# One 512-column product for the high and low parts of the activation in 24 feature units

**Trace summary.** The page is one execution under the profiler, slowest core; times in us unless marked ns, Lnnn a source line. Parts: engine busy times, 40 slices in busy tenths (PEclk is TensorE's granted clock), DMA queues, the critical chain, the costliest instruction groups (busy, mean ns, idle before and its releaser), DMA issues.

```text
span 2979.4 us, 41369 instructions
## 1 busy us (share of the span) xinstructions
PE 2936.6 (99%) x16792; PEld 2576.8 (86%) x16792; DVE 1935.5 (65%) x2265; ACT 1649.1 (55%) x1957; POOL 109.9 (4%) x87
## 2 busy tenths in 40 slices
PE   8999999999899999999999999999999999999998
PEld 8989988998777777777999988888899999888886
DVE  6767544544598988898676764555656677555554
ACT  6544444435487777777555544544445654444453
POOL 2222000000000000000000000000000000000000
PEclk9999999999899999999999999999999999999999
DMA  7545566645498989899555555555564545555553
GB/s 265 184 138 170 188 220 226 211 155 170 130 350 313 355 316 347 322 343 324 196 170 184 170 171 190 176 170 183 179 205 142 195 159 184 186 181 180 174 197 127
DMA packets 275545, 629.35 MB, mean 211 GB/s; under 512 B 18681, under 2 KB 28450, under 8 KB 258082
## 3 DMA queue, kind: packets, MB, share of 16 engines
q1 hardware_dynamic: 273890, 621.51, 60.7%
q10 hardware_dynamic: 1184, 4.20, 0.3%
q0 software_dynamic: 288, 1.05, 0.1%
HBM read 619.38 MB, written 7.34 MB: 210 GB/s over the span
## 4 chain that ended last, share of the span: by engine, by line
PE 82%; DVE 6%; issue 5%; ACT 4%; DMA 1%; SPq 0%; POOL 0%; ACTq 0%; POOLq 0%; DVEq 0%
PE pairs L646 17%; PE pairs L648 17%; PE pairs L647 17%; PE pairs L656 8%; PE pairs L658 7%; PE pairs L660 7%; DVE w_lo L1967 3%; PE misc L1118 2%; ACT w_hi L1369 2%; PE misc L805 1%; PE misc L1048 1%; PE misc L1004 1%; ACT scratch L1782 1%; DVE scratch L2648 1%; DMA raw<-in_w_down_dram 0%
## 5 line engine op out<-in xcount | busy, mean ns | idle before, releaser
L1967 DVE TENSOR_TENSOR w_lo<-raw,w_hi 128x1024 fp32r<-128x1024 f32 x1136 | 1386.4, 1242 | 851.9 <-ACT w_hi L1369 844.3
L1369 ACT ACTIVATE w_hi<-raw 128x1024 fp32r<-128x1024 f32 x1136 | 1182.7, 1059 | 940.7 <-PE pairs L648 581.5
L646 PE MATMUL pairs<-w_hi,a_hi 128*128 128x512 f32 x1664 | 659.1, 396 | 9.8 <-DVE w_lo L1967 7.1
L648 PE MATMUL pairs<-w_hi,a_lo 128*128 128x512 f32 x1664 | 649.1, 390 | 0.0
L647 PE MATMUL pairs<-w_lo,a_hi 128*128 128x512 f32 x1664 | 648.9, 390 | 0.0
L656 PE MATMUL pairs<-a_hi,w_hi 128*128 128x256 f32 x1920 | 551.1, 287 | 5.3 <-DVE w_lo L1967 5.3
L658 PE MATMUL pairs<-a_lo,w_hi 128*128 128x256 f32 x1920 | 544.1, 283 | 0.0
L660 PE MATMUL pairs<-a_hi,w_lo 128*128 128x256 f32 x1920 | 543.9, 283 | 0.0
L646 PEld LDWEIGHTS pairs<-w_hi,a_hi 128*128 128x128 f32 x1664 | 313.1, 188 | 82.9 <-DVE w_lo L1967 14.5
L656 PEld LDWEIGHTS pairs<-a_hi,w_hi 128*128 128x128 f32 x1920 | 369.1, 192 | 10.0 <-DVE w_lo L1967 6.9
L648 PEld LDWEIGHTS pairs<-w_hi,a_lo 128*128 128x128 f32 x1664 | 312.9, 188 | 66.3
(11 more groups left out here) (358 smaller groups left out, 2284.1 us busy)
## 6 DMA issues: line engine op xcount, KB each, us to landing
raw<-in_w_in_dram SPq DMA_DIRECT2D x232, 1024.0 KB, 5.1
raw<-in_w_out_dram SPq DMA_DIRECT2D x80, 1024.0 KB, 5.1
raw<-in_w_gate_dram SPq DMA_DIRECT2D x64, 1024.0 KB, 5.4
raw<-in_w_up_dram SPq DMA_DIRECT2D x64, 1024.0 KB, 5.7
raw<-in_w_down_dram SPq DMA_DIRECT2D x64, 1024.0 KB, 6.2
raw<-in_xattn_wk_dram SPq DMA_DIRECT2D x16, 1024.0 KB, 5.1
raw<-in_xattn_wv_dram SPq DMA_DIRECT2D x16, 1024.0 KB, 5.0
raw<-in_xattn_wq_dram SPq DMA_DIRECT2D x16, 1024.0 KB, 5.2
```

What stands on the lines that cost most here:

```text
L646: nc.tensor.matmul(o, hi[:, k, tok], w_hi[:, s, q, :], start=k == 0, stop=False)
L648: m = nc.tensor.matmul(o, lo[:, k, tok], w_hi[:, s, q, :], start=False, stop=last)
L1369: a.activation(w_hi[:, i % HSLOTS], raw[:, i // 2, 2 * (i % 2):2 * (i % 2) + 2, :], ACT.Copy).then_inc(hi_done, 1)
L1967: v.tensor_tensor(w_lo[:, i % HSLOTS], raw[:, i // 2, 2 * (i % 2):2 * (i % 2) + 2, :], w_hi[:, i % HSLOTS].bitcast(F32), ALU.subtract).the ...
```

**Old kernel.**

| what | before |
|---|---|
| time, median of 3 runs (lowest to highest) | 2982.56 us (2978.29 to 2985.07) |
| the profiled execution: time, span | 2982.28 us, 2979.4 us |
| TensorE busy in the span | 2936.6 us (99%) |
| VectorE busy | 1935.5 us (65%) |
| ScalarE busy | 1649.1 us (55%) |
| granted TensorE clock, mean | 0.995 |
| bytes moved by DMA | 629.35 MB, mean 211 GB/s |
| products of feature units, 256 columns | 7,296 |

**Computes.**

```python
proj = h @ w_in[l]                      # first block: u, q_in, f_in, i_in, g_in
u, q_in, f_in, i_in, g_in = jnp.split(proj, splits, axis=-1)
...
p = u @ w_in                            # each of the two hybrid layers
qk, v, o, z_a, ig, fg, xb, z_b = jnp.split(p, SPLIT_AT, axis=-1)
qk = jax.nn.silu(causal_dwconv(qk, qk_conv))
xc = causal_dwconv(xb, lru_conv_w) + lru_conv_b
y_b = rg_lru(xc, ...) * jax.nn.silu(z_b)
```

**Modification.** In 24 of the feature units (f and q of the first block, and in each layer three quarters of the xb and z_b units and all of qk) a weight tile's high part is multiplied once with a 512-column operand that holds the activation's high part and low part side by side; the low part of the weights meets the high part of the activation as before. The two 256-column results of the first product stand next to each other in a PSUM bank and are added by VectorE at eviction. A unit of 512 features becomes two of 256 features, each with 4 halves; a half now holds 4 k tiles of 256 features, and the rows that a load reads become 1 KB long instead of 2 KB. The scale of the norm is then multiplied in SBUF, once both parts stand there.

```diff
-        a_hi = sb("a_hi", [P, KT, S], F32R)
-        a_lo = sb("a_lo", [P, KT, S], F32R)
+        a_both = sb("a_both", [P, 2, KT, S], F32R)
+        a_hi, a_lo = a_both[:, 0], a_both[:, 1]
...
+            def narrow_unit(u, h, r, both, hooks):
+
+                pe.wait_ge(pair_read[r], u)
+                for i in range(HALVES // 2):
+                    pe.wait_ge(lo_done, h + (RAW_FREE + i + 1))
+                    wh, wl = (z[:, i].rearrange("p a (b n) -> p (a b) n", b=2) for z in (w_hi, w_lo))
+                    for q in range(4):
+                        k = 4 * i + q
+                        for f in range(2):
+                            o = pairs[:, r, f, :]
+                            fs = slice(f * P, (f + 1) * P)
+                            nc.tensor.matmul(o.rearrange("p (w t) -> p w t", w=2), wh[:, q, fs], both[:, :, k, :],
+                                             start=k == 0, stop=False, skip_group_check=True)
+                            m = nc.tensor.matmul(o[:, 0:S], wl[:, q, fs], both[:, 0, k, :], start=False,
+                                                 stop=k == KT - 1, skip_group_check=True)
+                    m.then_inc(used, 1)
...
+            def narrow_units(h0, n, view, first):
+
+                with sp.Fori(0, n) as j:
+                    for c in range(CHUNKS):
+                        chunk(c, j * HALVES + (h0 + 2 * c + 2),
+                              view[:, 8 * (c % 2):8 * (c % 2) + 8, bass.ds(j * COLS + (first + c // 2 * S), S)])
...
+            def add_narrow(dst, name, n):
+
+                u = U[name] + n
+                finished(dve, H[name] + (n + 1) * (HALVES // 2))
+                v.tensor_reduce(dst, pairs[:, u % 2].rearrange("p f (w t) -> p f t w", w=2), AX.X, ALU.add)\
+                 .then_inc(pair_read[u % 2], 1)
...
             def pad_in(l, i):
 
-                if i == 0:
-                    dve.wait_ge(xp_zero, l + 1)
-                if 8 * l + i:
-                    dve.wait_ge(conv_ok, 8 * l + i)
-                m, u = by_row(XP[:, :, CONV_W - 1:], *((f"lru{l}", 2 * i) if i < 4 else (f"qk{l}", i - 4)))
+                if i:
+                    u = pad_part(l, i, 1)
+                    copied(dve, u - 1)
+                    copied(dve, u)
+                    step(by_r_row(XP[:, :, CONV_W - 1:]))
+                    return
...
+                    if 4 <= m_ <= 8 and m_ % 2 == 0:
+                        todo[0].append(lambda: z_part(l, m_ // 2 - 1, 0))
+                    if m_ in (2, 4, 6, 8, 9, 10, 11):
+                        todo[7].append(lambda: pad_part(l, m_ // 2 if m_ <= 6 else m_ - 4, 0))
```

More of the change, by code:

```diff
@@ L478, in stage @@
             at_h += units * halves
-        for name, n in (("u", 2), ("f", 2), ("q", 2), ("i", 2), ("g", 2), ("mk", 4), ("mv", 4),
-                        ("wout", 4), ("wq", 4), ("wo", 4), ("moe", 48)):
+        stage("u", 2)
+        stage("f", 4, HALVES // 2)
+        stage("q", 4, HALVES // 2)
+        for name, n in (("i", 2), ("g", 2), ("mk", 4), ("mv", 4), ("wout", 4), ("wq", 4), ("wo", 4), ("moe", 48)):
             stage(name, n)
@@ L497, in program @@
         for l in range(LAYERS):
-            for name, n in (("lru", 8), ("qk", 4), ("wb", 4), ("voz", 12), ("wa", 4)):
+            stage(f"lru{l}", 2)
+            stage(f"narrow{l}", 12, HALVES // 2)
+            stage(f"qk{l}", 8, HALVES // 2)
+            for name, n in (("wb", 4), ("voz", 12), ("wa", 4)):
                 stage(f"{name}{l}", n)
@@ L519, in chunk, with narrow @@
                 sp.wait_ge(lo_done, count)
-                sp.dma_start(raw[:, c:c + 1] if len(src.shape) == 4 else raw[:, c], src).then_inc(landed[c], 16)
+                to = raw[:, c]
+                if src.shape[-1] == S:
+                    to = to.rearrange("p a (b n) -> p (a b) n", b=2)
+                sp.dma_start(to, src).then_inc(landed[c], 16)
+            def narrow(h0, view, first):
+                for c in range(CHUNKS):
+                    at = first + c // 2 * S
+                    chunk(c, h0 + 2 * c + 2, view[:, 8 * (c % 2):8 * (c % 2) + 8, at:at + S])
+            def narrow_units(h0, n, view, first):
+                with sp.Fori(0, n) as j:
+                    for c in range(CHUNKS):
+                        chunk(c, j * HALVES + (h0 + 2 * c + 2),
+                              view[:, 8 * (c % 2):8 * (c % 2) + 8, bass.ds(j * COLS + (first + c // 2 * S), S)])
             def units(h0, n, view, first):
@@ L546, in _ @@
             units(H["u"] + HALVES, 1, w_in, U0 + COLS)
-            units(H["f"], 2, w_in, F0)
-            units(H["q"], 2, w_in, Q0)
+            narrow_units(H["f"], 2, w_in, F0)
+            narrow_units(H["q"], 2, w_in, Q0)
             units(H["i"], 2, w_in, I0)
@@ L601, in _ @@
                 for j in range(4):
-                    units(H[f"lru{l}"] + 2 * j * HALVES, 1, w_in2[l], XB2 + j * COLS)
+                    h0 = H[f"lru{l}"] + 2 * j * HALVES
+                    if j:
+                        narrow(h0, w_in2[l], XB2 + j * COLS)
+                    else:
+                        units(h0, 1, w_in2[l], XB2)
                     for c in range(CHUNKS):
@@ L611, in _ @@
                                   .then_inc(wax_in, 16)
-                        chunk(c, H[f"lru{l}"] + (2 * j + 1) * HALVES + 2 * c + 2,
-                              w_in2[l][:, 4 * c:4 * c + 4, ZB2 + j * COLS:ZB2 + (j + 1) * COLS])
-                units(H[f"qk{l}"], 4, w_in2[l], QK2)
+                        h = h0 + HALVES + 2 * c + 2
+                        if j:
+                            at = ZB2 + j * COLS + c // 2 * S
+                            chunk(c, h, w_in2[l][:, 8 * (c % 2):8 * (c % 2) + 8, at:at + S])
+                        else:
+                            chunk(c, h, w_in2[l][:, 4 * c:4 * c + 4, ZB2:ZB2 + COLS])
+                narrow_units(H[f"qk{l}"], 4, w_in2[l], QK2)
                 with sp.Fori(0, 4) as j:
@@ L680, in pair_count, with narrow_pair @@
                 return u // 2 + PAIR_FREE
+            def narrow_unit(u, h, r, both, hooks):
[13 more added lines that the diff above has]
+                    m.then_inc(used, 1)
+                    if i in hooks:
+                        hooks[i]()
+            def narrow_pair(u, h, both, hooks={}):
+                for r in range(2):
+                    narrow_unit(pair_count(u + r), h + r * (HALVES // 2), r, both,
+                                {i - 4 * r: f for i, f in hooks.items() if i // 4 == r})
             def units(name, n, body, hi, lo, need={}):
@@ L781, in _ @@
             unit(pair_count(U["u"] + 1), H["u"] + HALVES, 1, mm_features, a_hi, a_lo, hooks={0: row_x_out})
[L782 to L785, removed]
+            for n in range(2):
+                narrow_pair(U["f"] + 2 * n, H["f"] + n * HALVES, a_both,
+                            hooks={i: (lambda c=2 * n + i // 4: turn(1, c, memx)) for i in (1, 5)})
+            for n in range(2):
+                narrow_pair(U["q"] + 2 * n, H["q"] + n * HALVES, a_both)
             def level(l):
@@ L1212, in _ @@
                         hooks = {1: (lambda j=j: lru_gates(l, j, 0)), 2: (lambda j=j: lru_gates(l, j, 1))}
-                    unit(pc(U[f"lru{l}"] + n), H[f"lru{l}"] + n * HALVES, n % 2, mm_features, a_hi,
-                         a_lo, need=ready(4 + l) if n == 0 else {}, hooks=hooks)
+                    if n < 2:
+                        unit(pc(U[f"lru{l}"] + n), H[f"lru{l}"] + n * HALVES, n % 2, mm_features, a_hi,
+                             a_lo, need=ready(4 + l) if n == 0 else {}, hooks=hooks)
+                    else:
+                        narrow_pair(U[f"narrow{l}"] + 2 * (n - 2), H[f"lru{l}"] + n * HALVES, a_both, hooks)
                 for n in range(4):
@@ L1218, in _ @@
                         hooks = {1: lambda: lru_gates(l, 3, 0), 2: lambda: lru_gates(l, 3, 1)}
-                    unit(pc(U[f"qk{l}"] + n), H[f"qk{l}"] + n * HALVES, n % 2, mm_features, a_hi,
-                         a_lo, hooks=hooks)
+                    narrow_pair(U[f"qk{l}"] + 2 * n, H[f"qk{l}"] + n * HALVES, a_both, hooks)
                 for n in range(4):
@@ L2085, in pooled, with sum_f @@
                 by_row_x(u_sb, "u", j)
+            def add_narrow(dst, name, n):
[3 more added lines that the diff above has]
+                 .then_inc(pair_read[u % 2], 1)
+            def sum_f(dst, name, n):
+                add_narrow(dst[:, 2 * n:2 * n + 2, :], name, n)
             def features(dst, name, j, ready):
-                u = by_row_x(dst[:, 4 * j:4 * j + 4, :], name, j)
-                copied(dve, u)
-                v.sem_inc(ready, 1)
+                copied(dve, U[name] + 2 * j)
+                copied(dve, U[name] + 2 * j + 1)
+                z = dst[:, 4 * j:4 * j + 4, :]
+                v.tensor_tensor(z, z, row_x.unsqueeze(1).to_broadcast([P, 4, S]), ALU.mult).then_inc(ready, 1)
             dve.wait_ge(consts, 4)
@@ L2112, in _ @@
                 run(1); scale_mem(c)
```

(64 more changed lines are left out.)

**Predicted.** The prediction took TensorE to bound the changed layer stages, busy 99.05 and 99.55 of 100 us. Its sum was 2982.6 - 23 (products saved) + 7 (VectorE's slips) = 2967 us, range 2957 to 2982.

**Effect.** About level: a run takes 0.33% more time than it did.

| | before | after |
|---|---|---|
| time, median (lowest to highest) of 13 runs each | 2982.53 us (2977.83 to 2987.06) | 2992.04 us (2985.47 to 2996.16) |
| ratio, 95% interval | | 1.0033 (1.0025 to 1.0041) |
| span of the profiled execution | 2979.4 us | 2994.3 us |

The account below looks back on a forecast made before the run.

Parts of the forecast that it names:

- the charge for VectorE: Changed layer units: VectorE's work rises from 18.7 to 21.1 of 22.1 us a unit, which fits; 7 us lost in both layers.
- slips: Both layers: VectorE runs in order and also makes the weights' low parts, so some delays reach TensorE, 7 us.
- The gain: 24 changed units: one product saved in each of 1,536 weight tiles, 0.015 us each, 23 us in all.
- the two terms: In the forecast sum: 23 us saved by TensorE's merged products, 7 us lost to VectorE's slips in both layers.
- The 96%: Fuller layer stretch: VectorE's expected busy share after the change, 21.1 of 22.1 us a unit.
- TensorE's time goes with the columns: Feature products: 0.12 us for 256 columns, 0.225 for 512; columns scale, about 0.015 us a product does not.
- The price of the additional operations: VectorE's evictions: two reductions and one SBUF multiplication replace one multiplication of 1.22 us, about 2.4 us more a unit.
- The way to the other side: 20 layer units: waits stretch VectorE's 21.1 us to some 24, each loses 1 us, end near 3000 us; slower 0.13.
- The structure: Pair buffers and 1 KB load rows: no charge, given half a unit of slack and a DMA share of 0.53.

**Why the prediction was wrong.**

**Main cause.** The merged product saves TensorE time, and VectorE's additional operations cost more. In the two layers VectorE has two more operations a unit (two reductions and a multiplication where one multiplication stood), and they hold up its splits of the weights, the subtractions that give the low parts that TensorE needs next. One of the four operations in each period of two units stands where VectorE works without a pause toward a split for which TensorE already waits, and TensorE waits 1.6 us there and not 0.5. In the two layers TensorE's delays between feature products rose from 11.8 to 32.8 us: 8.8 us at this one wait, the rest in smaller delays. The products themselves became 8.8 us shorter there, and 3.3 us in the first block. The changed kernel takes 2992.0 us; with VectorE's work as light as before, and the products, loads and hand-overs of the change, it takes 2968.3 us. The kernel before takes 2993.7 us, against 2981.3, when nothing but 40 operations of 1.2 us is added to VectorE's order at the change's places.

**The step that failed** is the charge for VectorE: that its work rises from 18.7 to 21.1 of 22.1 us a unit, "96%. It fits", and that slips cost 7 us in both layers. Against the kernel before, TensorE's delays grew by 21 us in the layers. Without the reductions the layers' stages take 613.5 us (307.87 + 305.61), with them 633.3 us (317.50 + 315.83): the additional work costs 19.9 us there, and nothing in the first block, whose f and q units take 92.3 us either way. (The two medians lie 23.8 us apart; most of the rest lies in the experts and the u units, whose code does not differ between the two kernels.) The gain was taken too large as well: 23 us, where the products became 12 us shorter (8.8 in the layers, 3.3 in the f and q units). With the two terms as measured the sum is 2982.5 - 12 + 21 = 2991.5 us, close to the measured 2992.0.

**Why a share of busy time misled.** The 96% was itself too high. It spread VectorE's work over 22.1 us a unit, but other products of TensorE lie between the units: a period of two units took 54.1 us before, 27 us a unit, and in the changed stages VectorE is busy 77% and 74% (245.41 of 317.50, 233.73 of 315.83 us). The loss came all the same, because VectorE's load is not even. Before the change, in each period, VectorE stood idle 3.89 + 5.04 + 4.06 + 4.30 = 17.3 us in four pieces, waiting for ScalarE's high parts of the weights, and between the last of these pauses and the first of the next period it worked 32 us without one (1491.75 to 1523.74 us in its timeline). Rows of the kernel before, from the end of that last pause to the split for which TensorE waits (its wait is the 0.52 us at 1505.32 us):

```profile
1491.75 1.23 DVE L1967 TENSOR_TENSOR w_lo<-raw,w_hi 128x1024 fp32r<-128x1024 f32 x1 [4.30 <-ACT w_hi L1369]
1493.04 0.38 PE L656 MATMUL pairs<-a_hi,w_hi 128*128 128x256 f32 x1
1504.07 1.20 DVE L1967 TENSOR_TENSOR w_lo<-raw,w_hi 128x1024 fp32r<-128x1024 f32 x1
```

VectorE comes out of the pause, in which ScalarE was at other work until 1490.7 us, without a lead: its split ends at 1492.98 us, and the product that takes it starts at 1493.04, 0.24 us after the one before and not the usual 0.12. To the end of the fourth split after that one VectorE needs 12.3 us (1492.98 to 1505.27), and TensorE uses up four halves in 4 x 8 x 0.36 = 11.5 us. So VectorE set the pace here already, and TensorE waited 0.5 us in every period. One more operation among these splits adds 1.14 us (its distance to the next one), and the wait grew by 1.1 us. That is the comparison that the charge needed, and an average over the stage hides it.

The change adds four operations of 1.22 us a period, 4.9 us. One stands in this short race, two later in the stretch without pauses, and one where VectorE would have paused. VectorE's pauses shrank to 13.9 us (1.62 + 3.97 + 3.96 + 4.30):

```profile
1531.17 1.23 DVE L2024 TENSOR_TENSOR w_lo<-raw,w_hi 128x1024 fp32r<-128x1024 f32 x1 [1.62 <-ACT w_hi L1426]
1536.36 1.22 DVE L2148 TENSOR_REDUCE scratch<-pairs 128x512 f32<-128x1024 f32 x1 [3.97 <-PE pairs L724]
1542.68 1.23 DVE L2024 TENSOR_TENSOR w_lo<-raw,w_hi 128x1024 fp32r<-128x1024 f32 x1 [3.96 <-ACT w_hi L1426]
```

The period grew to 55.4 us, although the products in it became some 1 us shorter (128 tiles x 8 ns). When nothing but operations of the same length was added to the kernel before at the change's places, TensorE's only wait for a split in a full period was the same one, 1.6 us long; behind the operations that stand later it did not wait. With 18 of these 40 operations, the one in the race among them, put ahead of splits for which VectorE waits on ScalarE anyway, the cost fell from 12.4 to 4.0 us at the same VectorE busy time. TensorE's wait was back at 0.5 us in the three periods of each layer whose operations were moved, and stayed at 1.6 us in the one whose were not.

The Trainium skill, page "Perfetto Trace Analysis", section "Identifying the Most-Contended Engine", says to find the bottleneck engine by occupancy, which for VectorE it also calls a fair measure of how close the engine is to its roofline. Here VectorE was busy 70% of the changed layer stages before (435.2 of 621.1 us) and TensorE 99% (617.1 us), and VectorE nevertheless set TensorE's pace once a period: no share over a whole stage shows that, and the row of the wait does.

**What held, and what was too large.** TensorE's time goes with the columns, and dropping one product of three gains a little, as forecast; the size was too large. The forecast took 0.36 us for three products of 256 columns and 0.345 for one of 512 and one of 256, 15 ns a tile and 23 us in all. Most tiles took 0.35 us. Without delays the mean is 0.348 us over the f and q units and, in the layers, 0.351 us with light VectorE work and 0.353 us with the change's own, against 0.361 us before. By the starts in the traces the products became 15 us shorter with light VectorE work (12.1 us in the layers, 3.3 in the first block) and 12 us with the change's own (8.8 and 3.3). What reaches the end is again less: with light VectorE work the layers' stages became 7.6 us shorter (621.1 to 613.5), because TensorE's delays rose from 11.8 to 16.3 us there: 12.1 - 4.5 = 7.6. A faster TensorE reaches the same splits earlier and waits longer for them. By the medians of the kernels with one and with two products for the high part of the weights, the merged product gains 10.3 us with light VectorE work (2978.6 to 2968.3) and 8 us with the change's own. Why a tile takes longer in the layers than in the first block stays open.

**The price of the additional operations** was right: a reduction of 1,024 elements out of PSUM takes 1.22 us, like the multiplication it stands beside. The Trainium skill, page "VectorE: DVE Perf Modes", section "The perf-mode tier table (the rule you actually need)", puts `tensor_reduce` at the plain speed (1x) for every type and place; the trace agrees, with 1.22 us for both.

**The way to the other side** was named: VectorE paces the layer units and the time ends near 3000 us. It said that waits between VectorE's own steps would stretch its 21.1 us to some 24, so that every unit loses 1 us. That VectorE paces TensorE came true; the mechanism did not. The stages lost 12.3 us in 20 units, 0.6 us a unit, and the loss comes at the splits behind the added operations: TensorE's wait grew from 0.5 to 1.6 us in one place of each period, and it now waits some 0.05 to 0.55 us at a few others.

**The structure** was rightly charged nothing: with three products a tile and light VectorE work, but units of 256 features and rows of 1 KB, the kernel takes 2978.6 us beside 2981.3 of the kernel before, ratio 0.999 (0.998 to 1.000).

**What to carry to other kernels.**

An engine that feeds the bottleneck is not judged by its busy share of a stage. Look for a place where the bottleneck already waits for it, however briefly, and go back from there in the feeder's timeline to its last pause. An operation added between the two reaches the end at almost full length. Here, the same operation behind that place, or ahead of a wait that the engine makes anyway, cost little or nothing. When a change saves the bottleneck a few per cent of its time and adds work to its feeder, compare the time of both engines over such a stretch first, and put the added work elsewhere if it can stand elsewhere.

**What the runs showed of the hardware.**

Halving the rows of a load from 2 KB to 1 KB cost these kernels no time (2978.6 us beside 2981.3 with light VectorE work and three products a tile), though the DMA engines had somewhat more to do. In the kernel after, a packet of 1 KB took 53 ns at the mean and one of 2 KB 98 ns, about 8% more for the same bytes. A 1 MB load of the weights issued in the two layer stages landed in 5.5 and 5.4 us at the median, in 5.2 us before. The queue's share of the 16 DMA engines went from 60.7 to 61.6% for the same 621.51 MB, with packets under 2 KB up from 28,450 to 126,754. In these kernels a product starts 0.12 us after one of 256 columns and about 0.23 us after one of 512, so nearly all its time goes with the columns, and dropping a third of the products while keeping the columns saved 2 to 4% of the products' time (0.361 us to between 0.348 and 0.353 us a tile).
